# A stage border in a streaming encoder: where the last stores are waited for, and where the next stage's first loads stand

## The diff under test

The last stores' semaphores `gate_stored` and `k_swapped` are made lasting, and are waited for in "delta" (by SyncE ahead of the load of the memory tokens; by GpSimd ahead of `put_keys`, which moves behind the first tile's masks; by TensorE at the first window score). The stores of `o_shift` and `o_h` move from the end of the stage to slot 98. The recurrence's stores are issued by GpSimd. The gate's product goes to another part of the room (`m` instead of `xc`), a slot later and after the last `h_last`. Of the six first weights of "delta", two stay at slot 98, two come behind the first token tile at slot 101, and two move to the start of "delta", as do the loads of the second token tile.

```diff
@@ -238,6 +238,7 @@
         S = self.st.sem
         if c == 0:
             pe.wait_ge(S("key_mask_in"), 16)
+            pe.wait_ge(S("k_swapped"), 32)
         for g in range(2):
             pe.matmul(bank[:, g * P:(g + 1) * P], self.q[c][64 * b:64 * b + 64, 2 * g:2 * g + 2].rearrange("p n t -> p (n t)"),
                       self.k[c][0 if b == g else 1][64 * b:64 * b + 64], start=True, stop=False, skip_group_check=True)
@@ -431,7 +432,7 @@
         xc, r, i_, a, m, sqk = (room[:, PAD + n * T:PAD + (n + 1) * T] for n in range(6))
         NOWN = T - OWN_COL
         hown = room[:, PAD + 6 * T:PAD + 6 * T + KM * NOWN].rearrange("p (f t) -> p f t", f=KM)
-        gate_all = xc[:, 0:KM * NOWN].rearrange("p (f t) -> p f t", f=KM)
+        gate_all = m[:, 0:KM * NOWN].rearrange("p (f t) -> p f t", f=KM)
         g2 = sqk[:, 0:MIX]
         prompt, samples = (lambda x: x[:, 0:SEQ]), (lambda x: x[:, SEQ:T].rearrange("p (b s) -> p b s", b=NB))
         padded = xp[:, 3 + SEQ:PAD].rearrange("p (b s) -> p b s", b=NB)
@@ -543,6 +544,10 @@
                     sp.dma_start(dst, src).then_inc(S(f"{kind}_stored"), 16)
                     if owned(x):
                         sp.dma_start(io["tokens"][n, TT - 1, 0:NS, f * P:(f + 1) * P], turned[kind][0:NS, count * P:(count + 1) * P]).then_inc(S(f"{kind}_stored"), 16)
+
+                def first_aside(first, end):
+                    for j in range(first, end):
+                        load_first_aside(sp, [w[:, 0:D].rearrange("p (k f) -> p k f", k=KD) for w in env["weights"]], io, j, st.sem)
                 sp.dma_start(vec[:], io["vec"]).then_inc(S("vec_in"), 16)
                 dense.load(sp, 0)
                 load_x(0, 0)
@@ -567,10 +572,6 @@
                         store_turned(x, "b", 2)
                     for x in at(BODY_AT, slot - 2):
                         store_turned(x, "v", 0)
-                    if slot == QKV_AT[KM] + 1:
-                        sp.wait_ge(dense.used, dense.closed_by[qkv[KM]])
-                        for b in range(2):
-                            sp.dma_start(env["room"].k_swapped[64 * b:64 * b + 64], env["room"].k[64 - 64 * b:128 - 64 * b]).then_inc(S("k_swapped"), 16)
                     for f in at(LX_AT, slot + 5):
                         if f:
                             sp.wait_ge(S("conv_stored"), 32 * f)
@@ -583,17 +584,16 @@
                         sp.wait_ge(dense.used, dense.closed_by[lx[f]])
                         sp.dma_start(io["o_conv_p"][f], xp[:, SEQ:SEQ + 3]).then_inc(S("conv_stored"), 16)
                         sp.dma_start(io["o_conv_s"][f], padded[:, :, NS:NS + 3]).then_inc(S("conv_stored"), 16)
-                    for f in at(LY_AT, slot - 4):
-                        sp.wait_ge(S("recurrence_out"), f + 1)
-                        sp.dma_start(io["branch"][0, :, f, OWN_COL:], ly[f % 2][:]).then_inc(S(f"recurrence_stored{f % 2}"), 16)
                     if slot == SQUARES_AT[KM - 1] + 3:
                         sp.wait_ge(S("squares_summed"), NTC * KM)
                         sp.dma_start(g2, io["g2"]).then_inc(S("g2_in"), 16)
-                    if slot == GATE_AT + 2:
-                        sp.wait_ge(S("gate_out"), KM)
-                        sp.dma_start(io["features"][5, :, :, own_cols], gate_all).then_inc(S("gate_stored"), 16)
                     if slot == ROOM_FREE_AT:
 
+                        for s in range(2):
+                            sp.wait_ge(S(f"last{s}"), NRW)
+                        sp.dma_start(io["o_shift"], last[:]).then_inc(S("stored"), 16)
+                        sp.wait_ge(S("h_last"), 3 * KM)
+                        sp.dma_start(io["o_h"], hl[:]).then_inc(S("stored"), 16)
                         sp.wait_ge(S("scanned"), KM)
                         sp.dma_start(env["room"].squares, io["delta_masks"].rearrange("p (n t) -> p n t", t=CH)).then_inc(S("squares_in"), 16)
                         sp.dma_start(env["room"].x, io["xt"][:, :, OWN:OWN + NO]).then_inc(S("own_x_in"), 16)
@@ -602,9 +602,10 @@
                         sp.wait_ge(S("v_turned"), UNITS)
                         sp.wait_ge(S("bonus"), KM)
                         sp.wait_ge(S("unit_key"), UNITS)
-                    if slot in (ROOM_FREE_AT, ROOM_FREE_AT + 2, ROOM_FREE_AT + 4):
-                        for j in range(slot - ROOM_FREE_AT, slot - ROOM_FREE_AT + 2):
-                            sp.dma_start(env["weights"][j][:, 0:D].rearrange("p (k f) -> p k f", k=KD), io["w_in"][Z_G + j]).then_inc(S(f"first_aside_in{j}"), 16)
+                        first_aside(0, 2)
+                    if slot == GATE_AT + 2:
+                        sp.wait_ge(S("gate_out"), KM)
+                        sp.dma_start(io["features"][5, :, :, own_cols], gate_all).then_inc(S("gate_stored"), 16)
                     if slot == FIRST_TILES_AT:
 
                         for kind in turned:
@@ -614,20 +615,17 @@
                         sp.wait_ge(S("bonus_stored"), 16 * KM)
                         sp.wait_ge(S("r_stored"), 16 * KM)
                         sp.wait_ge(S("b"), UNITS)
-                        for t in range(2):
-                            load_features(sp, env, io, t, st.sem)
-                            load_tokens(sp, env, io, t, st.sem)
-                for s in range(2):
-                    sp.wait_ge(S(f"last{s}"), NRW)
-                sp.dma_start(io["o_shift"], last[:]).then_inc(S("stored"), 16)
-                sp.wait_ge(S("h_last"), 3 * KM)
-                sp.dma_start(io["o_h"], hl[:]).then_inc(S("stored"), 16)
+                        load_features(sp, env, io, 0, st.sem)
+                        load_tokens(sp, env, io, 0, st.sem)
+                        first_aside(2, 4)
+                    if slot == QKV_AT[KM] + 1:
+                        sp.wait_ge(dense.used, dense.closed_by[qkv[KM]])
+                        for b in range(2):
+                            sp.dma_start(env["room"].k_swapped[64 * b:64 * b + 64], env["room"].k[64 - 64 * b:128 - 64 * b]).then_inc(S("k_swapped"), 16)
                 sp.wait_ge(S("stored"), 32)
                 sp.wait_ge(S("conv_stored"), 32 * KM)
-                sp.wait_ge(S("gate_stored"), 16)
                 for s in range(2):
                     sp.wait_ge(S(f"recurrence_stored{s}"), 16 * KM // 2)
-                sp.wait_ge(S("k_swapped"), 32)
 
             @block.gpsimd
             def _(pool):
@@ -669,6 +667,9 @@
                         pool.tensor_copy(hl[:, f, 0:1], m[:, SEQ - 1:SEQ]).then_inc(S("h_last"), 1)
                         pool.tensor_copy(hl[:, f, 1:], samples(m)[:, :, NS - 1]).then_inc(S("h_last"), 1)
                         pool.tensor_copy(hown[:, f], m[:, own_cols]).then_inc(S("h_last"), 1)
+                    for f in at(LY_AT, slot - 4):
+                        pool.wait_ge(S("recurrence_out"), f + 1)
+                        pool.dma_start(io["branch"][0, :, f, OWN_COL:], ly[f % 2][:]).then_inc(S(f"recurrence_stored{f % 2}"), 16)
                     for x in at(BODY_AT, slot - 2):
                         ends(x)
                     for x in at(BODY_AT, slot - 5):
@@ -840,8 +841,8 @@
                     if slot == GATE_AT - 1:
                         act.wait_ge(S("mixed"), 2 * NRW)
                         act.activation(gl[:], gl[:], ACT.Sigmoid).then_inc(S("gate_lora_in"), 1)
-                    if slot == GATE_AT:
-                        act.wait_ge(S("scanned"), KM)
+                    if slot == GATE_AT + 1:
+                        act.wait_ge(S("h_last"), 3 * KM)
                         for f in range(KM):
                             act.wait_ge(S("gate_lora"), f + 1)
                             act.copy(gate_all[:, f], bank_of["gate_lora", f][:, 0:NOWN]).then_inc(S("gate_out"), 1)
@@ -1395,6 +1396,10 @@
     eng.dma_start(env["V_tok"][tile_rows(t), t % 3], io["tokens"][0, tile_place(t), tile_rows(t)]).then_inc(S(f"V_in{t % 3}"), 16)
 
 
+def load_first_aside(eng, weights, io, j, S):
+    eng.dma_start(weights[j][:], io["w_in"][Z_G + j]).then_inc(S(f"first_aside_in{j}"), 16)
+
+
 def load_tokens(eng, env, io, t, S):
     src = io["tokens"][1:3, tile_place(t), tile_rows(t)].rearrange("n t f -> t n f")
     eng.dma_start(env["K_B_tok"][tile_rows(t), t % 2], src).then_inc(S(f"KB_in{t % 2}"), 16)
@@ -1513,8 +1518,13 @@
                 def store_branch(k):
                     eng.wait_ge(S("branch_out"), k + 1)
                     eng.dma_start(io["branch"][2, :, :, in_dram(k)], o_of(k)).then_inc(S(f"delta_out_stored{PIECES[k][0] % 2}"), 16)
+                aside.prompt.load_sinks(eng)
+                for j in range(4, WEIGHTS_EARLY):
+                    load_first_aside(eng, env["weights"], io, j, st.sem)
+                load_features(eng, env, io, 1, S)
+                load_tokens(eng, env, io, 1, S)
                 eng.dma_start(S0c[:], io["s0"]).then_inc(S("state0_in"), 16)
-                aside.prompt.load_sinks(eng)
+                eng.wait_ge(S("gate_stored"), 16)
```

(6 more changed lines are left out.)

## The computation

```python
xn = rmsnorm(x, norm_mix)
lru_x, lru_y, swa_p, rw, gl = jnp.split(xn @ w_in, IN_SPLITS, axis=-1)
xc, lru_buf = causal_dwconv(lru_x, lru_buf, lru_conv_w)
hA, lru_h = rg_lru(xc + lru_conv_b, ...)            # linear recurrence
oA = hA * jax.nn.gelu(lru_y)                        # "branch 0"
q, k, v = jnp.split(swa_p, ...)
oB, kb, vb = attend(q, k, v, swa_sink)              # window attention
oC, shift, S = rwkv_mix(rw, shift, S, ...)          # generalized delta rule
gates = jax.nn.sigmoid(gl + b_gate)
x = x + (sum(gates[n] * (o @ w_branch[n]) for n, o in enumerate((oA, oB, oC)))) @ w_out
x = x + cross_attn(...); x = x + conv_ffn(...); y = rmsnorm(x)
```

## The kernel as it stood

| | before |
|---|---|
| time, median of 3 runs | 990.9 us (990.33 to 993.97) |
| the profiled execution: its own time / span of its slowest core | 990.83 / 989.3 us |
| spans of the 8 cores | 973.4 to 989.3 us |
| PE busy, share of the span | 861.5 us, 87% |
| DVE / ACT / POOL busy | 483.1 / 332.5 / 127.8 us |
| DMA, whole span | 133.72 MB, mean 135 GB/s |
| 340 to 350 us: PE busy, granted clock, DMA share | 0.77 us, 0.50, 0.42 |
| 350 to 360 us: PE busy, granted clock, DMA share | 8.13 us, 0.84, 0.72 |
| 360 to 370 us: PE busy, granted clock, DMA share | 10.00 us, 0.84, 0.82 |

### One profiled run, no edit

The page is one execution under the profiler, slowest core; times in us unless marked ns, Lnnn a source line. Parts: engine busy times, 40 slices in busy tenths (PEclk is TensorE's granted clock), DMA queues, the critical chain, the costliest instruction groups (busy, mean ns, idle before and its releaser), DMA issues. The chain is left out here.

```text
span 989.3 us, 24626 instructions; the slowest of 8 cores (973.4 to 989.3 us)
## 1 busy us (share of the span) xinstructions
PE 861.5 (87%) x9077; PEld 781.3 (79%) x9077; DVE 483.1 (49%) x1115; ACT 332.5 (34%) x671; POOL 127.8 (13%) x312
## 2 busy tenths in 40 slices
PE   5998989898988288879889999997959989999996
PEld 4896778677768277868788888876849969999996
DVE  3568686868855034444554543443234121577601
ACT  6564756657683013122111211111141221322201
POOL 0001110111101013020230230220000000122200
PEclk9999999999976679779889999898559987999999
DMA  8224232423446764321443243204039952788750
GB/s 257 81 64 94 70 115 66 128 73 104 112 141 171 202 199 129 93 62 45 110 130 90 85 137 97 80 24 153 12 108 320 324 221 91 237 269 268 241 175 28
DMA packets 78932, 133.72 MB, mean 135 GB/s; under 512 B 17184, under 2 KB 50848, under 8 KB 78304
## 3 DMA queue, kind: packets, MB, share of 16 engines
q1 hardware_dynamic: 71504, 104.93, 35.3%
q0 software_dynamic: 6880, 25.07, 8.2%
q10 hardware_dynamic: 432, 2.14, 0.6%
HBM read 113.98 MB, written 18.11 MB: 134 GB/s over the span
## 5 line engine op out<-in xcount | busy, mean ns | idle before, releaser
L209 PE MATMUL mix_dense<-x_hi,win_win_hi 128*128 128x384 f32 (+2 forms) x432 | 141.6, 341 | 18.5 <-DVE x_lo L863 11.7
L209 PE MATMUL mix_dense<-x_lo,win_win_hi 128*128 128x384 f32 (+2 forms) x432 | 134.8, 325 | 0.0
L1339 PE MATMUL delta_aside<-room,weights 128*128 128x146 f32 (+1 forms) x640 | 128.9, 349 | 2.1 <-ACT room L1249 2.1
L1339 PEld LDWEIGHTS delta_aside<-room,weights 128*128 128x128 f32 x640 | 102.2, 202 | 12.4 <-issue 2.2
L209 PEld LDWEIGHTS mix_dense<-x_hi,win_win_hi 128*128 128x128 f32 x432 | 88.7, 205 | 28.0 <-issue 27.1
L1579 ACT COPY delta_off_times_inverse<-delta_inverse 128x256 f32<-128x256 f32 (+1 forms) x86 | 31.0, 360 | 202.3 <-PE delta_inverse L1812 200.5
L209 PEld LDWEIGHTS mix_dense<-x_lo,win_win_hi 128*128 128x128 f32 x432 | 88.7, 205 | 0.3
L209 PE MATMUL mix_dense<-x_hi,win_win_lo 128*128 128x384 f32 (+2 forms) x432 | 83.2, 321 | 4.9 <-DVE win_win_lo L182 4.9
L209 PEld LDWEIGHTS mix_dense<-x_hi,win_win_lo 128*128 128x128 f32 x432 | 70.5, 201 | 6.3 <-issue 6.0
L2347 PE MATMUL late_dense<-room,weights 128*128 128x146 f32 x560 | 70.7, 287 | 0.0
L2347 PEld LDWEIGHTS late_dense<-room,weights 128*128 128x128 f32 x560 | 70.1, 189 | 0.0
(11 more groups left out here) (344 smaller groups left out, 1514.2 us busy)
## 6 DMA issues: line engine op xcount, KB each, us to landing
win_win_raw<-in_w_in SPq DMA_DIRECT2D x28, 512.0 KB, 4.1
weights<-in_w_in POOLq DMA_DIRECT2D x18, 512.0 KB, 4.3
weights<-in_w_up SPq DMA_DIRECT2D x18, 512.0 KB, 5.0
weights<-in_w_mem_kv POOLq DMA_DIRECT2D x16, 512.0 KB, 4.3
AR<-in_w_up SPq DMA_DIRECT2D x10, 512.0 KB, 4.8
B_K<-scratch_features SPq DMA_DIRECT2D x16, 256.0 KB, 6.5
K_B_tok<-scratch_tokens SPq DMA_DIRECT2D x8, 512.0 KB, 6.0
weights<-in_w_down SPq DMA_DIRECT2D x8, 512.0 KB, 4.8
```

Of the source, the lines that this page charges most:

```text
L209: mm = pe.matmul(self.bank(u, banks), w[j % 2][:, k, :], x[:, k, col:col + n], start=(i == 0), stop=(i == len(products) - 1), skip_group_c ...
L1339: mm = pe.matmul(self.out(u), left, right, start=(k == 0), stop=(k == KD - 1), skip_group_check=True)
```

## On the chip

Change in run time: -1.2%.

| | before | after |
|---|---|---|
| time of the undisturbed executions | 990.33 to 993.97 us | 979.28 and 979.75 us |
| ratio to before, 95% interval | | 0.9877 (0.9844 to 0.9911) |
| spans of the 8 cores in the profiled execution | 973.4 to 989.3, mean 983.4 us | 963.0 to 977.7, mean 971.8 us |
| TensorE idle at the border, mean of 8 cores | 15.7 us | 3.7 us |
| last matmul of "mix" ends, mean of 8 cores | 331.3 us | 330.0 us |

Two of the four executions after were disturbed (1028.94 and 1052.26 us, with one die at a granted clock of 0.78 to 0.84), and executions of that kind are left out of every ratio and mean in this document.

The account below looks back on a forecast made before the run. Around the border the kernel was taken as bound by the border itself, SyncE's last issues and landings holding the stage open. 990.9 - 11.3 - 1.5 + 1.5 = 979.6, say 979.5 us, range 973.5 to 986.5 us.

Parts of the forecast that it names:

- The sum: Whole kernel: 990.9 - 11.3 - 1.5 + 1.5 = 979.6 us, said as 979.5 us.
- two smaller terms: Beside the border's gain: 1.5 us gained at the last weight tile, 1.5 us charged for late weights in the next stage.
- The border: Between the first two stages: landings leave the path, next stage begins at 335.4 instead of 346.7 us, 11.3 us gained.
- The last weight tile: End of first stage: TensorE waits 3.5 us for it; two next-stage weights sharing DMA come later, perhaps 1.5 us gained.
- The transfers moved into the next stage's first round: Next stage's first round, DMA engines already 72 to 82% busy: four moved transfers make weights late, 1.5 us charged.
- The strongest rival: Next stage's first round: moved 2.3 MB starve TensorE by over 11 us, later clock lower; about 993 us, no separate chance.

## Afterwards

### Why the prediction was right

The main cause of the outcome: before the change SyncE held the first stage open until its last stores and the key swap had landed, and issued loads of the next stage up to shortly before that; TensorE stood idle for 15.7 us (mean of the cores). After it, the stage closes 2.0 us after SyncE's last issue and the idle stretch is 3.7 us. The mean core got shorter by 11.6 us: 12.0 us of idle time less, a first stage that ends 1.3 us earlier and a second one that takes 1.9 us longer. The kernel went to 979.28 and 979.75 us from 990.9, a ratio of 0.9877 (0.9844 to 0.9911).

- The sum. It was forecast as 979.5 us and came out at 979.28 and 979.75 us. That closeness is luck: the interval of the ratio alone spans 6.6 us, one of the two smaller terms failed in its reason, and the other can't be confirmed. The 11.3 us of the border are what carried the forecast.
- The border, forecast as 11.3 us gained from SyncE's chain (end of the last issue, plus 2 us for clearing the semaphores and the barrier). Right: the idle stretch shrank by 12.0 us. The 2 us were read from one pair of rows, and measured 2.0 to 2.1 us (mean of the cores) in every kernel in which nothing had to land. With the waits put back alone (loads moved, recurrence stored from GpSimd) the ratio was 0.9930 and the idle stretch 8.8 us; with the loads put back alone (and the recurrence on SyncE) 0.9939 and 7.7 us. These two, as all kernels named here beside the two of the change, ran on another chip. Each half gives about 60 to 70% of the 12 us, because the moved loads also shorten the landing: the store of `o_h` took 7.6 us with the second token tile's loads ahead of it and 3.8 us without them. The next stage's first transfer was forecast at 335.4 us and stood at 333.97 on the same core: 0.5 us because SyncE reached the last weights earlier, and 0.9 us because it issued them and the key swap in 0.89 and 1.16 us and not in 1.24 and 1.73. The wait for the key swap alone, added to the changed kernel, left 7.9 us of idle time and a ratio of 0.9933.
- The last weight tile, forecast as 1.5 us gained because two weights of the next stage no longer share the DMA engines with it. This step failed in its reason: from issue to use the tile took 11.8 us before and 12.3 us after (mean of the cores), so it was not served faster, and TensorE's wait for it went from 3.4 to 3.1 us only. The first stage did end 1.3 us earlier. The tile was issued 2.1 us earlier (311.3 instead of 313.4 us), as SyncE no longer stands waiting for the last result of the recurrence ahead of those loads. The prediction had not counted that part of the change at all. What it is worth was measured on one chip in two kernels that differ up to the border in nothing else: with the recurrence stored by SyncE the tile was issued at 314.1 us and the first stage ended at 331.8, with it stored by GpSimd at 311.9 and 330.6. That the 1.3 us came close to the forecast 1.5 is luck; TensorE also arrived at this wait 1.5 us earlier after the change, and why is open.
- The transfers moved into the next stage's first round (2.5 MB, not the 2.3 MB of the prediction), charged with 1.5 us. In the round for which it was charged no loss is seen. The DMA share of the first 20 us went from 0.82 to 0.96 on core 6, but TensorE was busy for 16.08 us of them in both kernels. ScalarE's copy of the second tile's gram product, the first work that needs the moved features, came 42.5 us after the stage's start before and 42.0 us after, and the copy of the eighth tile 266.4 and 266.2 us after it (mean of the cores). Whether the move costs something all the same is open, as said below.
- The strongest rival, TensorE starving by more than 11 us and a lower clock for having rested less: it did not happen. The granted clock of the whole execution was 0.901 to 0.911 on cores 0 to 3 before and 0.908 to 0.917 after, and 0.876 to 0.908 on cores 4 to 7 before and 0.905 to 0.910 after. In the first 20 us of the stage it was 0.77 before and 0.80 after (mean of the cores).
- What stays open: from its first matmul to the first one of the last stage, "delta" took 1.9 us longer after the change (380.0 and 381.9 us, mean of the cores), and all of that lies behind the first 266 us. On the second chip the one kernel whose loads had not moved into "delta" took 377.5 us for it, and the three whose loads had took 379.4, 380.5 and 380.6. Both chips point the same way, 1.9 us on the first and 1.9 to 3.1 on the second, against the 1.5 us charged; but single cores lie between 373 and 386 us before and between 375 and 389 after, so the size is not settled, and no run shows what would cause it. The share of the recurrence's part in the time was not told apart either: 0.9902 (0.9865 to 0.9939) without it.

### What to carry to other kernels

At the border of two stages, list what the closing engine's stream still holds after the last compute: every landing it waits for and every issue. If a landing is needed only by a later reader, let its semaphore outlive the stage and wait for it at the reader; all such waits must go, since the last landing still waited for sets the border (7.9 us of idle time with one such wait left, 8.8 us with all of them). Then look at what stands ahead of urgent loads in an in-order issuing stream: one store that waits for a late result delays every load behind it (here the last weight tile by about 2 us), and another engine's stream can take it.

### What the runs showed of the hardware that was not expected

- A 4 KB store took 7.6 us to land with 2.5 MB of loads (a token tile and two weights) issued in the 7 us ahead of it (5.6 to 8.9 us on the 8 cores), and 3.8 us with 1.2 MB there (3.4 to 4.7 us). A tiny transfer at the end of a queue is priced by what is ahead of it.
- A weight tile with about 1 MB of loads issued soon behind it took 11.8 us from issue to use, and 12.3 us with these loads gone. Loads issued behind it in the same queue showed no effect that could be told from the scatter (10.4 to 14.1 us on single cores).
- This stage started with its DMA engines 96% busy for 20 us, at 288 GB/s (core 6), and TensorE was busy for as long in these 20 us as with them 82% busy (16.08 us).
